# One stage for queries, u blocks and V blocks; row norms by five-column roots with the affine step on ScalarE; all V rows of the prompt added beside the u blocks

## The diff under test

- Queries, u blocks and V blocks of a layer become one stage, with one numbering of weight blocks, `w` (16 + 128 + 128), through the same three buffers. The scratch of the queries and of the V blocks lies in the tiles `g`, `hi` and `lo`. GpSimd takes the low parts of the first 19 blocks, VectorE the others.
- All 128 V rows of the prompt are gathered and added beside the u blocks (before 96), so the list of gathers there has 256 items (before 224) over the same blocks.
- Norms: ScalarE squares, VectorE adds pairs of chunks, and TensorE sums by 128-token tiles into 5 columns. Root and reciprocal are of 128x5; ScalarE widens, TensorE spreads it over PSUM. The affine step is on ScalarE, the low part on VectorE. The final norm is one VectorE operation a chunk.
- Modulation slabs have three buffers in most stages (in the prologue the third is the tile `pos`). The Fourier tables are loaded and split in the norm ahead of them. In the mixer output, two of the modulation's products come earlier.

```diff
-def sum_of_squares(nc, pe, ones, sq, sq_ready, sq_used, psums, n):
...
-        for (a, b), ps in zip(SEGS, psums):
-            mm = nc.tensor.matmul(ps[:, 0:b - a], ones[:], sq[:, c % 2, a:b], start=c == 0, stop=c == n - 1)
+class Norm:
...
+    def pair(self, dve, p):
+        dve.wait_ge(self.squared, 2 * p + 2)
+        x = self.sq[:, 2 * (p % 2), :]
+        self.nc.vector.tensor_tensor(x, x, self.sq[:, 2 * (p % 2) + 1, :], ALU.add).then_inc(self.paired, 1)
...
+                mm = self.nc.tensor.matmul(self.ss[:, t, :], self.sq[:, 2 * (p % 2), t * P:(t + 1) * P], self.m["ones"][:, 0:4],
+                                           start=p == 0 and t == 0, stop=p == NC // 2 - 1 and t == TILES - 1)
...
+        self.nc.vector.reciprocal(self.inv[:], self.std[:]).then_inc(self.inverted, 1)
...
+        self.nc.scalar.copy(self.wide[:], self.inv[:].unsqueeze(2).to_broadcast([P, TILES, P])).then_inc(self.widened, 1)
...
+            mm = self.nc.tensor.matmul(self.bc[:, t, :], self.wide[:, t, :], self.m["mats"][:, IDENT, :], start=True, stop=True)
+class Affine:
...
+        self.nc.vector.tensor_tensor(self.xn[:, c % 2, :], n.xT[:, c, :], n.rstd, ALU.mult).then_inc(n.normed, 1)
...
+            self.nc.scalar.activation(self.h[:, c % 2, a:b], self.xn[:, c % 2, a:b], ACT.Identity, bias=self.add(c, k),
+                                      scale=self.mul(c, k)).then_inc(n.h_done, 1)
+        act.wait_ge(n.h_done, 2 * (c + 1))
+        self.nc.scalar.copy(self.hi[:, c, :], self.h[:, c % 2, :]).then_inc(n.hi_done, 1)
...
+        self.nc.vector.tensor_tensor(self.lo[:, c, :], self.h[:, c % 2, :], self.hi[:, c, :].bitcast(F32), ALU.subtract).then_inc(n.lo_done, 1)
...
+POOL_SPLITS = NSC + 3
-EARLY_ROWS = 6 * TOPK
...
-        if ROW_LAG <= n < EARLY_ROWS + ROW_LAG:
+        if n >= ROW_LAG:
             order.append((False, n - ROW_LAG))
-    return order
+    return order + [(False, n) for n in range(PAIRS - ROW_LAG, PAIRS)]
...
-def query_stage(nc, m, tag, d, l, hi, lo, val, idxf):
-def experts_in_stage(nc, m, tag, d, l, hi, lo, val, idxf, a_dram, g_dram, x_dram, eidx, ew, eg, fidx, cell, fg, acc):
-def experts_out_stage(nc, m, tag, v_dram, g_dram, a_dram, x_dram, gate, eidx, ew, fidx, cell, fg, acc):
+def experts_stage(nc, m, tag, d, l, hi, lo, val, idxf, a_dram, g_dram, x_dram, eidx, ew, eg, fidx, cell, fg, acc):
...
+            for w in range(POOL_SPLITS):
+                pool.wait_ge(hi_done, w + 1)
+                nc.gpsimd.tensor_tensor(wlo[:, w % 3, :], raw[:, w % 3, :], whi[:, w % 3, :].bitcast(F32), ALU.subtract).then_inc(lo_done, 1)
             pool.wait_ge(listed, 1)
...
+            pool.wait_ge(row_done, PAIRS)
...
+            for j in range(2):
+                pool.wait_ge(stored[j], 16 * (P // 2))
+            for n in range(BATCH):
+                value(n)
...
+            for n in range(NSC):
+                scan(n)
+            dve.wait_ge(moved, NSC)
             for b in range(P):
-                if b + 2 < P:
-                    split_lo(b + 2)
+                if POOL_SPLITS <= NSC + b + 2 < NSC + P:
+                    split_lo(NSC + b + 2)
...
             product(0)
             for s in range(P):
-                v.tensor_tensor(vlo[:, s % 3, :], raw[:, s % 3, :], vhi[:, s % 3, :].bitcast(F32), ALU.subtract).then_inc(v_lo, 1)
+                split_lo(U_END + s)
                 if s + 1 < P:
                     product(s + 1)
...
                 if s >= LAG:
                     add_rows(s - LAG)
```

More of the change, by code:

```diff
@@ L121, with __init__ @@
 class Modulation:
-    def __init__(self, nc, sm, es, m, d, l, first, count, behind=None):
+    def __init__(self, nc, sm, es, m, d, l, first, count, behind=None, third=None, buffers=3):
         self.nc, self.m, self.d, self.l, self.first, self.count = nc, m, d, l, first, count
         self.at = behind.at + behind.count if behind else 0
+        tag = f"{l}{first}"
         if behind:
-            self.full, self.used, self.slab = behind.full, behind.used, behind.slab
+            self.slab, self.full, self.used = behind.slab, behind.full, behind.used
@@ L134, in __init__ @@
         else:
[L135 to L145, removed]
-        for n in range(self.count):
-            if self.at + n >= 2:
-                sp.wait_ge(self.used[n % 2], (self.at + n) // 2)
-            sp.dma_start(self.slab[:, n % 2], self.d["ada_w"][self.l * SLABS + self.first + n]).then_inc(self.full[n % 2], 16)
+            buffers = 2 if third is not None else buffers
@@ new lines, in __init__ @@
+            own = es.enter_context(nc.sbuf_tensor(f"slab{tag}", [P, buffers, NC, SLAB], F32))
+            self.slab = [own[:, j] for j in range(buffers)] + ([third] if third is not None else [])
+            self.full, self.used = [sm(f"slab{tag}_full{j}") for j in range(len(self.slab))], sm(f"slab{tag}_used")
+        self.nb = len(self.slab)
+        self.rows_ready, self.turned, self.steps, self.placed = (
+            sm(f"{x}{tag}") for x in ("rows_ready", "mod_turned", "mod_steps", "window_placed"))
@@ new lines, in __init__, with load @@
+        self.window = es.enter_context(nc.sbuf_tensor(f"window{tag}", [P, NC, WINDOW], F32))
+        self.fold = es.enter_context(nc.sbuf_tensor(f"fold{tag}", [P, LANES], F32))
+        self.rows = es.enter_context(nc.sbuf_tensor(f"modrows{tag}", [P, SLAB], F32))
+        self.sums = es.enter_context(nc.psum_tensor(f"modsums{tag}", [P, SLAB], F32))
+        self.mod_ps = es.enter_context(nc.psum_tensor(f"modps{tag}", [P, SLAB // P, 2 * count], F32))
+    def load(self, sp, after=None):
+        for n in range(self.count):
+            g = self.at + n
+            if after and g == after[0]:
+                sp.wait_ge(after[1], after[2])
+            if g >= self.nb:
+                sp.wait_ge(self.used, g - self.nb + 1)
+            sp.dma_start(self.slab[g % self.nb], self.d["ada_w"][self.l * SLABS + self.first + n]).then_inc(self.full[g % self.nb], 16)
@@ L165, in products @@
                 mm = self.nc.tensor.matmul(self.sums[g * LANES:(g + 1) * LANES, :], self.window[:, c, w0:w0 + LANES],
-                                           self.slab[:, n % 2, c, :], start=n == 0 and c < GROUPS,
+                                           self.slab[at % self.nb][:, c, :], start=n == 0 and c < GROUPS,
                                            stop=n == self.count - 1 and c >= NC - GROUPS)
-            mm.then_inc(self.used[n % 2], 1)
+            mm.then_inc(self.used, 1)
     def take_rows(self, act):
-        for s in self.used:
-            act.wait_ge(s, (self.at + self.count) // 2)
+        act.wait_ge(self.used, self.at + self.count)
         self.nc.scalar.copy(self.rows[:], self.sums[:]).then_inc(self.rows_ready, 1)
@@ new lines, with __init__, normalise, shift @@
+class Affine:
+    def __init__(self, norm, nc, es, tag, mul, add, hi, lo):
+        self.norm, self.nc, self.mul, self.add, self.hi, self.lo = norm, nc, mul, add, hi, lo
+        self.xn, self.h = (es.enter_context(nc.sbuf_tensor(tag + x, [P, 2, T], F32)) for x in ("xn", "h"))
+    def normalise(self, dve, c):
+        n = self.norm
+        if c == 0:
+            dve.wait_ge(n.spread_out, 1)
+        if c >= 2:
+            dve.wait_ge(n.h_done, 2 * (c - 1))
+        self.nc.vector.tensor_tensor(self.xn[:, c % 2, :], n.xT[:, c, :], n.rstd, ALU.mult).then_inc(n.normed, 1)
+    def shift(self, act, c):
+        n = self.norm
+        act.wait_ge(n.normed, c + 1)
+        if c >= 2:
+            act.wait_ge(n.lo_done, c - 1)
+        for k, (a, b) in enumerate(SEGS):
+            self.nc.scalar.activation(self.h[:, c % 2, a:b], self.xn[:, c % 2, a:b], ACT.Identity, bias=self.add(c, k),
+                                      scale=self.mul(c, k)).then_inc(n.h_done, 1)
+        act.wait_ge(n.h_done, 2 * (c + 1))
+        self.nc.scalar.copy(self.hi[:, c, :], self.h[:, c % 2, :]).then_inc(n.hi_done, 1)
+    def low(self, dve, c):
+        n = self.norm
+        dve.wait_ge(n.hi_done, c + 1)
+        self.nc.vector.tensor_tensor(self.lo[:, c, :], self.h[:, c % 2, :], self.hi[:, c, :].bitcast(F32), ALU.subtract).then_inc(n.lo_done, 1)
+    def chunks(self, dve):
+        self.normalise(dve, 0)
+        self.normalise(dve, 1)
+        for c in range(NC):
+            self.low(dve, c)
+            if c + 2 < NC:
+                self.normalise(dve, c + 2)
+        dve.wait_ge(self.norm.lo_done, NC)
@@ L217, in prologue_stage @@
         pos, cond = sb("pos", [P, NC, S_DEC]), sb("cond", [P, NC, 2])
[L218 to L223, removed]
+        norm = Norm(nc, sm, es, m, "pro_")
+        affine = layer_affine(nc, m, es, "pro_", 0, 0, norm, hi, lo)
+        now = Modulation(nc, sm, es, m, d, 0, 0, 4, third=pos[:])
+        later = Modulation(nc, sm, es, m, d, 0, 4, 4, behind=now)
         block = es.enter_context(nc.Block())
@@ L239, in _ @@
             for c in range(NC):
[L240 to L245, removed]
+                act.wait_ge(added, c + 1)
+                norm.square(act, c)
```

(210 more changed lines are left out.)

575 lines of the change are left out of this document (194 added, 381 removed).

## The computation

```python
def rmsnorm(x, g):
    y = x * lax.rsqrt(jnp.mean(x * x, axis=-1, keepdims=True) + EPS) * g

def peer(h, wq, k1, k2, u_tab, v_tab):      # 16384 experts, 8 heads, 16 experts a head
    q = (x @ wq).reshape(t, PEER_HEADS, 2, PEER_DK)
    s1 = jnp.einsum('thd,hnd->thn', q[:, :, 0], k1)
    s2 = jnp.einsum('thd,hnd->thn', q[:, :, 1], k2)
    v1, i1 = lax.top_k(s1, PEER_TOPK); v2, i2 = lax.top_k(s2, PEER_TOPK)
    ...                                      # best 16 sums of pairs: eidx, gates = softmax
    act = jax.nn.gelu(jnp.einsum('phkd,pd->phk', u_tab[eb], xb))
    return jnp.einsum('phk,phkd->pd', gb * act, v_tab[eb])

def trunk(x, cond, s0, prm):
    for l in range(DEPTH):
        mod = silu(cond) @ prm['ada_w'][l] + prm['ada_b'][l]
        sh1, sc1, g1, sh2, sc2, g2 = jnp.split(mod, 6, axis=-1)
        h = rmsnorm(x, prm['norm1_g'][l]) * (1 + sc1) + sh1
        mix = ...                            # layer 0: delta net and convolution; layer 1: Fourier mixing
        x = x + g1 * mix
        h = rmsnorm(x, prm['norm2_g'][l]) * (1 + sc2) + sh2
        x = x + g2 * peer(h, ...)
    return rmsnorm(x, prm['final_norm_g']), states
```

## Where the time went without the edit

| what | before |
|---|---|
| median of three runs | 4149.93 us (4147.3 to 4150.11) |
| profiled execution, its span | 4148.07 us, 4146.3 us |
| PE, DVE, ACT, POOL busy | 3789.7, 3049.9, 1599.6, 1639.4 us |
| mean granted TensorE clock | 0.953 of full speed |
| TensorE idle ahead of the V products (layers 0 and 1) | 21.4 and 21.1 us, ended by DVE's low part of the factors, L1195 |
| VectorE at the end of layer 0's u blocks | its last work at 1782.18, first of the V stage at 1790.79 |

### Its profile

How to read it: one execution, slowest core, us unless ns; L and a number is a source line. 1 busy time by engine, 2 the same in 40 slices (tenths; PEclk the granted TensorE clock), 3 DMA queues, 4 the chain that set the end, 5 groups by cost and what they waited for, 6 DMA issues and landing times. The chain is left out here.

```text
span 4146.3 us, 57771 instructions
## 1 busy us (share of the span) xinstructions
PE 3789.7 (91%) x21519; PEld 3432.8 (83%) x21519; DVE 3049.9 (74%) x5615; ACT 1599.6 (39%) x2924; POOL 1639.4 (40%) x1132
## 2 busy tenths in 40 slices
PE   5988887798999999979999867999999999799996
PEld 3988886698788888879999656987888888799996
DVE  3758784467887878758888824678878787588887
ACT  2330002122466656523333231224666565233332
POOL 1002120130444444467787301304444444688772
PEclk7999997899999999999999988999999999899998
DMA  6200002323899999989999702238999999999995
GB/s 243 67 26 21 1 1 92 112 91 119 297 311 324 324 335 313 324 314 382 384 378 368 303 34 71 87 117 302 312 323 324 335 313 324 315 378 378 388 377 196
DMA packets 586321, 1006.08 MB, mean 243 GB/s; under 512 B 307776, under 2 KB 374592, under 8 KB 581696
## 3 DMA queue, kind: packets, MB, share of 16 engines
q1 hardware_dynamic: 430400, 532.50, 39.0%
q0 software_dynamic: 118784, 402.85, 26.8%
q10 hardware_dynamic: 36864, 67.13, 4.5%
HBM read 876.48 MB, written 125.83 MB: 242 GB/s over the span
## 5 line engine op out<-in xcount | busy, mean ns | idle before, releaser
L793 PE MATMUL p0ups<-hi,p0uwhi 128*128 128x512 f32 x1024 | 409.5, 400 | 3.8 <-DVE p0uwlo L914 2.9
L793 PE MATMUL p1ups<-hi,p1uwhi 128*128 128x512 f32 x1024 | 408.5, 399 | 2.8 <-DVE p1uwlo L914 2.8
L793 PE MATMUL p0ups<-lo,p0uwhi 128*128 128x512 f32 x1024 | 401.0, 392 | 0.0
L793 PE MATMUL p0ups<-hi,p0uwlo 128*128 128x512 f32 x1024 | 400.1, 391 | 0.0
L793 PE MATMUL p1ups<-lo,p1uwhi 128*128 128x512 f32 x1024 | 400.1, 391 | 0.0
L793 PE MATMUL p1ups<-hi,p1uwlo 128*128 128x512 f32 x1024 | 399.8, 390 | 0.0
L1224 PE MATMUL p0vps<-p0vwhi,p0vvhi 128*128 128x384 f32 x1024 | 344.1, 336 | 21.4 <-DVE p0vwlo L1195 21.4
L1224 PE MATMUL p1vps<-p1vwhi,p1vvhi 128*128 128x384 f32 x1024 | 344.3, 336 | 21.1 <-DVE p1vwlo L1195 21.1
L1224 PE MATMUL p1vps<-p1vwlo,p1vvhi 128*128 128x384 f32 x1024 | 343.9, 336 | 0.0
L1224 PE MATMUL p1vps<-p1vwhi,p1vvlo 128*128 128x384 f32 x1024 | 343.7, 336 | 0.0
L1224 PE MATMUL p0vps<-p0vwlo,p0vvhi 128*128 128x384 f32 x1024 | 343.6, 336 | 0.0
(11 more groups left out here) (488 smaller groups left out, 10835.2 us busy)
## 6 DMA issues: line engine op xcount, KB each, us to landing
p0uraw<-in_u SPq DMA_DIRECT2D x128, 512.0 KB, 6.1
p0vraw<-in_vrows SPq DMA_DIRECT2D x128, 512.0 KB, 6.0
p1uraw<-in_u SPq DMA_DIRECT2D x128, 512.0 KB, 6.0
p1vraw<-in_vrows SPq DMA_DIRECT2D x128, 512.0 KB, 6.4
slab<-in_ada_w SPq DMA_DIRECT2D x24, 2048.0 KB, 8.2
a_scratch<-p0ua_out ACTq DMA_DIRECT2D x128, 256.0 KB
a_scratch<-p1ua_out ACTq DMA_DIRECT2D x128, 256.0 KB
g_scratch<-p0ug SPq DMA_DIRECT2D x64, 384.0 KB, 9.8
```

The lines of the kernel that those rows point to most:

```text
L793: mm = nc.tensor.matmul(psums[b % 2][:], x[:, b % 3, c * P:(c + 1) * P], y[:, c, S_CTX:T], start=c == 0 and n == 0, stop=c == NC - 1 and n ...
```

## Forecast, written ahead of the run

The prediction took TensorE to pace the expert blocks, with gains only where it idles between stages. Its terms, 36 + 6 + 28 + 8 + 7 + 13 + 3 - 10 = 91 us, gave 4059 us, range 4025 to 4098.

## Measured

Faster: a run takes 1.7% less time than it did.

The changed kernel takes 4081.76 us (median of 4 runs, 4079.14 to 4083.89) beside 4150.02 (4 runs) for the kernel before: a ratio of 0.9833, 95% interval 0.9816 to 0.985. The gain is 68.3 us, or 1.7%, clear of the noise. The profiled execution took 4080.74 us, its span is 4078.9.

A forecast was written before the change was run, and what follows sets the result against it.

The forecast's parts named there:

- Norms, 59 us forecast: Norms, prologue, mixer output: 14 us each in two norms, 8 with Fourier tables, 7 prologue, 13 final norm, 3 mixer output.
- GpSimd's subtraction held the chunk at 2.91 us: In the norms: a chunk held to 2.91 us by GpSimd's subtraction should take 1.7 on VectorE and ScalarE.
- Routing begins 18 us earlier: 36 us over two layers.: Queries to u blocks: both engines run on, GpSimd does three weight splits, routing begins some 18 us earlier; 36 us gained.
- Averaged VectorE has room: u blocks: 32 more rows of 1.28 us in each layer; VectorE has room on average, so 5 us a layer charged.
- The idle moves rather than goes: u to V blocks: GpSimd's gathers start only once the last activation is stored, so only 3 us a layer gained.
- TensorE no longer waits for its first factors: u to V blocks: TensorE's wait for its first factors ends; part of the 3 us a layer counted there.
- The way to be slower: u blocks: 32 gathers of 512 KB stretch them 51 us a layer; with missed routing shift 4195 us; chance of slower 0.03.

## Looking back

### Why the prediction was right on the outcome and 23 us too low

The main cause of the gain is the shorter norms and what goes with them, the new modulation buffers and Fourier tables. In the trace 49.1 of the 67.4 us lie outside the expert stages (53.1 gained, 4.0 lost in the output projections), and the new norms alone, beside the old expert stages, gain 48.8 us there. The merged expert stage gave the other 18.3 us, and 17.7 alone, with the old norms. So by the traces the parts add up.

By the times they do not: with the new norms alone the kernel took 4121.43 us, 30.9 below the kernel before, and with the merged stage alone 4127.15, 22.5 below; the sum is 53.4 of the 68.3 measured. What is missing, some 15 us where each gain is known to about 7, shows in the V blocks: behind the new norms the old V blocks took 540.6 and 537.5 us, and 527.3 and 526.3 in the kernel before, 24.5 us more, in an execution 7.9 us above its median. The merged stage has 32 rows fewer there and took 525. Why the same V code got slower behind faster norms is open.

*Norms, 59 us forecast.* Right in mechanism, and nearly in size: 53.1 us. The final norm (12.1 for 13), the prologue (6.3 for 7) and the mixer output (3.1 for 3) came as read from the rows; the norm with the Fourier tables gave 11.2 instead of 8. The two norms ahead of the queries gave 9.2 and 11.2, not 14. That GpSimd's subtraction held the chunk at 2.91 us is borne out by the trace before: VectorE's affine pair took 0.80 us ahead of GpSimd's first subtraction and 2.13 beside it.

```profile
802.46 0.80 DVE L349 TENSOR_SCALAR n20h<-n20xn,amul,mod 128x128 f32<-128x128 f32 x2
...
804.03 2.13 DVE L349 TENSOR_SCALAR n20h<-n20xn,amul,mod 128x128 f32<-128x128 f32 x2
804.10 1.53 POOL L371 TENSOR_TENSOR lo<-n20h,hi 128x640 fp32r<-128x640 f32 x1 [197.27 <-ACT hi L323]
```

The chunk fell to 1.86 us, not to 1.7: ScalarE's two affine pieces (1.20) and its cast (0.72) set it. The Trainium skill's page "ScalarE: Activation LUTs", section What ACT_TABLE_LOAD costs, gives such an operation 186 ns, 93 for each of its two per-partition operands and 0.833 an element, hence by our estimate 0.48 us for 128 columns and 0.80 for 512; the trace agrees with 490 and 799 ns. Two pieces, and not the columns alone, were to be counted. And the shorter sums saved little, as the changed trace shows:

```profile
778.39 4.08 PE L228 MATMUL n20ss<-ones,n20sq 128*128 128x4 f32 x20 [4.27 <-DVE n20sq L222]
782.64 4.43 PE L228 MATMUL n20ss<-ones,n20sq 128*128 128x4 f32 x20 [0.18 <-DVE n20sq L222]
...
788.41 2.50 PE L247 MATMUL n20bc<-mats,n20wide 128*128 128x128 f32 x10 [1.34 <-ACT n20wide L242]
```

Forty matmuls of four columns take 8.5 us and the spread 2.5, at granted clocks of 0.52 and 0.50, near the lower of TensorE's two levels, after an idle of 4.27 us, so the way from the last addition to the first normalized chunk fell only from 19.23 to 16.72 us. The output projections, the second with the Fourier mixing ahead of it, lost 4.0 us, which nothing here explains.

*"Routing begins 18 us earlier: 36 us over two layers."* This is the step that failed. Routing did begin earlier, by 17.7 and 14.9 us counted from the first cast of the queries. But the forecast took VectorE's gap for TensorE's. TensorE's own gap in the kernel before, from its last query product (969.13) to its first u product (984.22), was 15.1 us, and some 6 of them were work: the turning of the prompt, 32 matmuls from this row on.

```profile
977.98 0.77 PE L772 MATMUL p0ubank<-mats,hi 128*128 128x128 f32 x2 [8.84 <-PEq L71]
```

In the changed kernel the first u product came 17.0 and 16.3 us earlier, but the turning now stands behind it, between two u blocks, and stretches that step from 5.44 to 9.0 us. By the activation of the fifth u block the gain at TensorE was 13.5 and 11.7 us: 25.2 in place of 36. TensorE's timeline in the changed kernel, the first matmuls of the turning and the u product that follows the last:

```profile
967.31 0.38 PE L824 MATMUL p0usc<-mats,hi 128*128 128x128 f32 x2
...
970.80 0.48 PE L864 MATMUL p0ups<-hi,p0uwhi 128*128 128x512 f32 x1
```

*"Averaged VectorE has room", 5 us a layer for 32 more rows.* Somewhat under-sized: from the fifth activation to the last the two layers took 14.2 us longer than before, for 10 forecast. Without these 32 rows the kernel took 4064.04 us, 17.7 less, of which the trace shows 12.6 in the u blocks: 6 to 9 us a layer, not 5. From block 20 to block 119 the u blocks hardly grew (623.57 us before, 624.48 and 625.75 after; 623.6 without the rows), so room on average there was. About 3 us a layer of the price fall at the end of the stage: the last eight activations took 45.4 us before, 51.5 after and 48.8 and 48.4 without the rows. There the last activations stand on ScalarE behind splits of V blocks:

```profile
1753.75 1.04 ACT L906 CAST p0uwhi<-p0uraw 128x1024 fp32r<-128x1024 f32 x1 [6.39 <-DMA p0uraw<-in_vrows]
...
1755.12 0.59 ACT L948 ACTIVATE p0ua_out<-p0ups 128x512 f32<-128x512 f32 x1
```

With five stores moved behind the loads in their queue, the last activation came at 1757.28 instead of 1755.12 and the time stayed (4082.97). The Trainium skill's "Trainium Kernel Development and Optimization", section Key Constraints, says that DMAs issued from the several queues run on the same 16 DMA engines and interleave; this run changed the order in one queue alone and does not test it. Which of the transfers there delay the loads was not told apart.

*What the sum had no term for: what the V blocks gain when the rows leave them.* Against the kernel before this is small: the V blocks took 525.0 and 525.2 us for 527.3 and 526.3, 3.4 us less. With the 12.6 that the rows cost in the u blocks by the trace, moving them was worth a loss of some 9 us by our estimate, near the 10 booked. Behind the new norms it is not: with the same 32 rows put back beside the V blocks of the changed kernel it took 4093.28 us, 11.5 more. The V blocks then took 541.8 and 532.0 us at a DMA share of 0.99 to 1.03, with TensorE busy for 116.94 of 120 us in one window and VectorE waiting 64.6 us in layer 0 for loads of the factors; without the rows they took 525, with TensorE never idle past the first blocks.

*"The idle moves rather than goes", 3 us a layer into the V blocks.* Right: from the last activation to the gathered activations it is 27.1 and 28.5 us, before 29.2 and 30.2, a gain of 3.8 for the 6 forecast. But "TensorE no longer waits for its first factors" did not come: it waits 5.58 and 4.95 us for them, since on ScalarE the last activation and the first factor stand behind the split of a V block whose load came late (6.39 us of waiting in layer 0). The wait for the gathered activations is long because GpSimd starts its first gather at 1761.16, when the last activation is stored, and issues 16 of them, one every 1.25 us. TensorE's idle of 17.35 us in layer 0 ends when VectorE makes the fourth factor behind this wait. With VectorE's V additions eight blocks behind instead of two, TensorE does not stop there, and the kernel took 4060.65 us, 21.1 less.

*The way to be slower, DMA stretching the u blocks by 51 us a layer.* It did not happen: over most of layer 0's u blocks the DMA share rose from 1.01 to 1.04, and what it moved from 320 to 340 GB/s, with TensorE busy throughout; in the window forecast from, 325 became 377 GB/s. A share just over 1 did not mean that nothing more could be moved.

Together: norms and prologue 6 below their terms, the projections 4 lower, and the expert stages 14 lower (18.3 for 32) make the 24 us by which the span's gain of 67.4 missed 91. The expert stages' 18.3 are 25.2 at the start of the u blocks (36 forecast), −14.2 in them (−10), 3.8 up to the gathered activations (6) and 3.4 in the V blocks (0). The outcome lay in the range because the norms, the larger half of the sum, were nearly right and the range of 73 us was wide enough for the rest.

### What to carry to other kernels

When two stages are merged, count the gain at the engine that paces them: an earlier start of a helper engine is worth only the idle time of the pacing engine that it ends, and work that ran ahead of the stage for free may then stand inside it. When work moves from one stage to another, price both ends, best by leaving it out once: here the same 32 rows cost 17.7 us in one place and 29.2 in the other, and in the kernel before the V blocks with them took only some 3 us more than without. And where an in-order engine waits for a long chain, put its waiting work behind the work that the pacing engine needs: a lag of eight blocks instead of two gave 21.1 us, with some 8 us a layer already paid back at its end.

### What the runs showed of the hardware

A stage close to the DMA's limit was not only slower but uneven: with rows gathered beside them the V blocks took from 526 to 542 us in six stages of three kernels (two of them, with the same V code, 526 to 527 and 538 to 541), at DMA shares of 0.99 to 1.03 in the windows shown. At nearly the same share it moved 379 and 385 GB/s where TensorE was never idle, and 361 to 367 where it was. Without the rows the V blocks took 525 to 526 us in eight stages of four kernels. In one window the u blocks carried 377 GB/s at a share of 1.07 without holding up TensorE.

Matmuls of four columns cost nearly as much as matmuls of 128. Windows of the changed kernel: the sums of a norm, its spread, and the turned prompt.

```profile
778.40:786.90 8.50, 8.32 (x40) 8.23 (x40) 2.48 (x3) 4.33 (x6) 0.00 (x0) 0.52 0.99 421
788.40:790.90 2.50, 2.49 (x14) 2.27 (x18) 0.00 (x0) 0.00 (x0) 0.00 (x0) 0.50 1.01 433
967.30:970.80 3.50, 3.50 (x34) 3.49 (x32) 3.40 (x21) 2.81 (x3) 0.00 (x0) 1.00 0.30 117
```

The forty of four columns take 0.21 us each at a granted clock of 0.52, close to the lower of its two levels (1.2 of 2.4 GHz), with the weight loads busy for 8.23 of the 8.50 us. The ten of 128 columns that spread the root take 0.25 us each at 0.50 (2.50 us in all, the second window), and the 32 of 128 columns that turn the prompt 0.11 us each at 1.00. The second window also shows the DMA moving 433 GB/s at a share of 1.01, so that the share alone does not tell how much more can be moved.
